# Unsplit products for six input units, and layer norm and sample softmax ahead of the prompt's head rounds

### What is the reference?

```
h = x + 0.5 * rmsnorm(swiglu(rmsnorm(x)))                    # feed-forward 1
a = rmsnorm(h) @ w_in                                        # conv | pool | q | k | v | qi | ki | wi
q, k, qi, ki = rope(q), rope(k), rope(qi), rope(ki)
y_c = silu(layernorm(causal_conv31(glu(a_conv)))) @ conv_pw
y_p = (windowed means of a_pool - a_pool) @ pool_w * pool_scale
score = sum over index heads of wi * relu(qi . ki / 8)
y_a = softmax(q . k / 8 over the top-k positions by score) . v
      # prompt: k = 64; sample: k = 256 of 1024 cached + 1 new
h = h + rmsnorm([y_c | y_p | y_a] @ w_out)
h = h + 0.5 * rmsnorm(swiglu(rmsnorm(h)))                    # feed-forward 2
```

### What was edited?

1. Units 9 to 14 (`DIRECT`) are no longer split. GpSimd writes `x_all` = h times the gain, unrounded, and TensorE multiplies the raw weights with it in plain float32, one product instead of three passes. Their raw slots come free when TensorE is done with them.
2. Rotary products: VectorE makes two scaled copies from PSUM (by rstd*cos and rstd*sin), TensorE adds the first (identity matrix) and the permuted second in one accumulation, ScalarE copies the result out. Before, TensorE permuted and VectorE did three operations more.
3. `vx` (first values) lies over `x_hi` and `x_lo`. With units 9 to 14 off those tiles its loads start after unit 8 and not after unit 14.
4. The layer norm, the sample's scores and its softmax come ahead of and between the prompt's head rounds on all engines; the last four `top8` and the second batch of keys move with them; PSUM banks are dealt anew.
5. The SiLU after the layer norm is made of a tanh: c/2 * (1 + tanh(c/2)), and the square root precedes the exponentials.

```diff
+DIRECT = range(U_MIX + 9, U_MIX + 15)
...
     sync:
-                if not isinstance(i, int) or n >= RAW:
+                if n % UNITS - RAW in DIRECT:
+                    sp.wait_ge(sem["unit_done"], FIRST["unit_done"] + n - RAW + 1)
+                elif not isinstance(i, int) or n >= RAW:
...
-                sp.wait_ge(sem["unit_done"], at_layer(L, "unit_done", U_MIX + N_IN - 1))
-                first_values(L, 0, places)
+                sp.wait_ge(sem["unit_done"], at_layer(L, "unit_done", DIRECT.start))
+                for q in range(2):
+                    read(2 * q)
+                    first_values(L, q, places)
...
     scalar:
+                def rope(x, bank):
+                    ropes[0] += 1
+                    act.wait_ge(sem["perm"], at_layer(L, "perm", ropes[0]))
+                    act.activation(x, PS[:, bank, 0:NT], ACT.Copy).then_inc(sem["rope"], 1)
...
-                for m in range(12, 18):
-                    split(L, u0 + m)
+                for j in range(4):
+                    if j < 3:
+                        split(L, u0 + 15 + j)
+                    rope(aq[:, j, :], 2)
...
     vector:
-                def rope(x, bank, own=None):
-                    tt(tmp, PS[:, bank, 0:NT], con[:, C_SIN:C_SIN + NT], AL.mult)
-                    b = step(L, tt(x, x if own is None else own, con[:, C_COS:C_COS + NT], AL.mult))
-                    after(L, b)
-                    tt(x, x, tmp, AL.add).then_inc(sem["rope"], 1)
+                def products(m, also=()):
+                    src = PS[:, 6 if m == 2 else m % 2, 0:NT]
+                    chunk(m, *also, *((part[:, slot, i, :], src, (1.0, turn[:, i, :])) for i in range(2)))
...
-                split(L, u0 + 12)
-                plain(10, aq[:, 1, :])
-                rope(aq[:, 0, :], 2)
+                products(10)
                 digit(1)
                 count(2)
...
-                masked(0)
+                ts(half_ln[:, :], pars[:, LNG:LNG + 4], 0.5, None, AL.mult).then_inc(sem["c_half"], 1)
                 above()
-                masked(1)
-                norm(0)
                 ranked = equals()
-                norm(1)
-                masked(2)
+                top8()
+                top8()
+                (centre the conv output: c_cent)
                 selected = chosen(ranked)
-                heads_out(0)
-                norm(2)
-                masked(3)
-                heads_out(1)
-                norm(3)
-                heads_out(2)
-                heads_out(3)
-                (c_cent; sample scores, softmax; reciprocal and layer norm)
+                (bias for the prompt; sample scores and maximum)
+                masked(0)
+                (sample softmax scaled: p_snorm, dg)
+                masked(1)
+                norm(0)
+                (reciprocal, layer norm: c_norm)
+                masked(2)
+                norm(1)
+                heads_out(0)
+                (silu product)
+                masked(3)
+                norm(2)
+                ...
+                norm(3)
...
     tensor:
+                def whole(m):
+                    raw_ready(pe, L, u0 + m)
+                    pe.wait_ge(sem["x_all"], at_layer(L, "x_all", KD))
+                    pe.wait_ge(sem["chunk"], at_layer(L, "chunk", m - 1))
+                    for k in range(KD):
+                        ins = pe.matmul(PS[:, m % 2, 0:NT], raw[:, (u0 + m) % RAW, col(k)], x_all[:, k, :],
+                                        start=(k == 0), stop=(k == KD - 1))
+                    ins.then_inc(sem["unit_done"], 1)
...
-                    return pe.matmul(PS[:, bank, 0:NT], con[:, which:which + 128], x, start=True, stop=True)
+                    for i, which in enumerate((own, other)):
+                        ins = pe.matmul(PS[:, bank, 0:NT], con[:, which:which + 128], part[:, slot, i, :],
+                                        start=(i == 0), stop=(i == 1))
...
+                keys(0); taps(0, 2); digit(6); taps(2, 2); digit(7); taps(4, 4); fold(); scores(0)
+                (conv sums c_sum, c_var); keys(1); (s_s); scores(1); (transposes of psm: p_st)
+                softmax_t(0); scores(2); values(0); mixed(0); values(1)
+                softmax_t(1); scores(3); mixed(1); softmax_t(2); (o_st); (unit 15, conv)
+                mixed(2); (unit 15, pool); softmax_t(3); mixed(3)
...
     gpsimd:
+                for i, d in enumerate(ORDER):
+                    pool.wait_ge(sem["h_new"], at_layer(L, "h_new", i + 1))
+                    pool.tensor_tensor(x_all[:, d, :], h[:, d, :],
+                                       pars[:, PREM + d:PREM + d + 1].to_broadcast([128, NT]), AL.mult).then_inc(sem["x_all"], 1)
...
-                pool.wait_ge(sem["unit_done"], at_layer(L, "unit_done", U_MIX + N_IN - 1))
+                pool.wait_ge(sem["unit_done"], at_layer(L, "unit_done", DIRECT.start))
                 (loads of the other first values)
```

More of the change, by code:

```diff
@@ L151, in build @@
         stp = place("stp", [128, 2, NB, PB + 1], F32)
+        turn = place("turn", [128, 2, NT], F32, s_heads)
+        part = place("part", [128, 2, 2, NT], F32, s_heads)
+        assert s_heads[0] <= s1[0]
+        x_all = place("x_all", [128, KD, NT], F32, s_whole)
         qi = place("qi", [128, 2, NT], F32, s1)
@@ L306, in _ @@
                 end = L * UNITS + U_MIX + 21
-                for n in range(n, end):
+                for n in range(n, L * UNITS + DIRECT.stop):
                     unit(n)
-                    if n >= end - 6:
-                        read((1, 3, 5, 7, 0, 2)[n - end + 6])
-                sp.wait_ge(sem["unit_done"], at_layer(L, "unit_done", U_MIX + N_IN - 1))
-                first_values(L, 0, places)
+                sp.wait_ge(sem["unit_done"], at_layer(L, "unit_done", DIRECT.start))
+                for q in range(2):
+                    read(2 * q)
+                    first_values(L, q, places)
+                for n in range(L * UNITS + DIRECT.stop, end):
+                    unit(n)
+                    if n < end - 2:
+                        read((1, 3, 5, 7)[n - end + 6])
                 for q in range(KV):
                     batch(kT, L, q, places[2 * q + 1], "k_used", q + 1)
-                first_values(L, 1, places)
                 for q in range(KV):
@@ L340, in split_free, with split @@
         def split_free(e, L, u, i=0):
-            e.wait_ge(sem["unit_done"], at_layer(L, "unit_done", i * RAW + (u - SPLIT + 1)))
+            back = SPLIT + (len(DIRECT) if u in range(DIRECT.stop, DIRECT.stop + SPLIT) else 0)
+            e.wait_ge(sem["unit_done"], at_layer(L, "unit_done", i * RAW + (u - back + 1)))
         @block.scalar
         def _(act):
-            def split(L, u, i=0, first=False):
+            def split(L, u, i=0):
                 raw_ready(act, L, u, i)
-                if not first:
-                    split_free(act, L, u, i)
-                act.activation(w_hi[:, u % SPLIT, :], raw[:, u % RAW, :], ACT.Copy).then_inc(sem["w_hi"], 1)
+                split_free(act, L, u, i)
+                act.activation(w_hi[:, u % SPLIT, :], raw[:, u % RAW, :], ACT.Copy) \
+                    .then_inc(sem["w_hi"], 1 + (len(DIRECT) if u == DIRECT.stop else 0))
             def warm(i, func):
@@ L421, in tanh @@
                     act.activation(cg[:, c, :], cg[:, c, :], ACT.Tanh, scale=0.5).then_inc(sem["tanh"], 1)
-                for m in range(3, 7):
+                ropes = [0]
+                def rope(x, bank):
+                    ropes[0] += 1
+                    act.wait_ge(sem["perm"], at_layer(L, "perm", ropes[0]))
+                    act.activation(x, PS[:, bank, 0:NT], ACT.Copy).then_inc(sem["rope"], 1)
+                for m in range(3, 6):
                     split(L, u0 + m)
+                rope(qi[:, 0, :], 2)
+                rope(qi[:, 1, :], 3)
+                split(L, u0 + 6)
+                rope(ki[:, :], 4)
                 tanh(0)
@@ L442, in mixer @@
                 act.activation(X[:, PAST:], PS[:, 6, 0:1], ACT.Copy).then_inc(sem["idx_x"], 1)
-                split(L, u0 + 10)
-                split(L, u0 + 11)
+                rope(ak[:, :], 2)
                 act.wait_ge(sem["v_t"], at_layer(L, "v_t", 1))
@@ L474, in exps, with heads_in @@
                     ins.then_inc(sem["p_exp"], 1)
[L476 to L479, removed]
+                def heads_in(j):
                     for a in range(2):
@@ L488, in mixer @@
[L488 to L494, removed]
@@ L499, in mixer @@
+                for k, bank in enumerate((0, 4)):
+                    ins = act.activation(pTs[:, 4 * k:4 * k + 4, :].rearrange("p c (q r) -> p c q r", q=4),
+                                         PS[:, bank, :].rearrange("p (c q x) -> p c q x", c=4, q=4)[:, :, :, 0:16],
+                                         ACT.Copy)
+                ins.then_inc(sem["p_stc"], 1)
+                exps(1)
+                heads_in(0)
+                heads_hi(0)
```

(161 more changed lines are left out.)

158 lines of the change are left out of this document (74 added, 84 removed).

### What did one profiled run look like?

How to read it: one execution, slowest core, us unless ns; L and a number is a source line. 1 busy time by engine, 2 the same in 40 slices (tenths; PEclk the granted TensorE clock), 3 DMA queues, 4 the chain that set the end, 5 groups by cost and what they waited for, 6 DMA issues and landing times.

```text
span 1204.8 us, 28977 instructions
## 1 busy us (share of the span) xinstructions
PE 1104.7 (92%) x9500; PEld 1044.8 (87%) x9500; DVE 774.2 (64%) x1244; ACT 541.6 (45%) x866; POOL 209.2 (17%) x233
## 2 busy tenths in 40 slices
PE   5999999978679999999989999999786799999997
PEld 4999999867348899999989999998663699999996
DVE  3766644789954766664466666457998466666546
ACT  4444434532345544443454444345223555444436
POOL 3211100210510312110031111011215021211002
PEclk9999999998869999999999999999896799999999
DMA  7454566343454355555435456553425434555551
GB/s 248 170 202 174 194 230 226 113 132 103 94 141 138 105 175 185 181 186 181 158 91 195 175 197 225 204 192 113 127 80 116 131 123 158 177 188 177 188 175 39
DMA packets 92302, 192.96 MB, mean 160 GB/s; under 512 B 12338, under 2 KB 50418, under 8 KB 92098
## 3 DMA queue, kind: packets, MB, share of 16 engines
q1 hardware_dynamic: 89730, 187.44, 46.9%
q0 software_dynamic: 2496, 4.55, 1.6%
HBM read 189.35 MB, written 2.59 MB: 159 GB/s over the span
## 4 chain that ended last, share of the span: by engine, by line
PE 47%; issue 39%; DVE 5%; POOL 3%; ACT 2%; POOLq 2%; DMA 1%; DVEq 0%; SPq 0%; ACTq 0%
PE PS L1001 14%; PE PS L1002 14%; PE PS L1003 14%; PE PS L1035 2%; DVE w_lo L556 1%; POOLq L1453 1%; PE PS L1047 1%; PE PS L1050 1%; PE PS L1046 1%; POOL h L1412 1%; ACT w_hi L351 1%; DVE wk L680 1%; POOL vx L1454 1%; DMA raw<-in_wts 1%; DVE wk L691 0%
## 5 line engine op out<-in xcount | busy, mean ns | idle before, releaser
L556 DVE TENSOR_TENSOR w_lo<-raw,w_hi 128x1024 fp32r<-128x1024 f32 x312 | 413.2, 1324 | 315.3 <-ACT w_hi L351 312.9
L1001 PE MATMUL PS<-x_hi,w_hi 128*128 128x264 f32 x1552 | 448.7, 289 | 10.5 <-DVE w_lo L556 10.5
L351 ACT ACTIVATE w_hi<-raw 128x1024 fp32r<-128x1024 f32 x312 | 328.3, 1055 | 267.5 <-PE PS L1003 264.3
L1002 PE MATMUL PS<-x_lo,w_hi 128*128 128x264 f32 x1552 | 445.0, 287 | 0.0
L1003 PE MATMUL PS<-x_hi,w_lo 128*128 128x264 f32 x1552 | 444.7, 287 | 0.0
L1001 PEld LDWEIGHTS PS<-x_hi,w_hi 128*128 128x128 f32 x1552 | 297.6, 192 | 11.7 <-DVE w_lo L556 11.3
L1002 PEld LDWEIGHTS PS<-x_lo,w_hi 128*128 128x128 f32 x1552 | 297.7, 192 | 0.1
L1003 PEld LDWEIGHTS PS<-x_hi,w_lo 128*128 128x128 f32 x1552 | 296.1, 191 | 0.0
L1001 PE MATMUL PS<-h_hi,w_hi 128*128 (+1 forms) x832 | 237.3, 285 | 3.4 <-issue 3.0
L1003 PE MATMUL PS<-h_hi,w_lo 128*128 (+1 forms) x832 | 237.1, 285 | 0.0
L1002 PE MATMUL PS<-h_lo,w_hi 128*128 (+1 forms) x832 | 236.4, 284 | 0.0
(11 more groups left out here) (262 smaller groups left out, 981.8 us busy)
## 6 DMA issues: line engine op xcount, KB each, us to landing
raw<-in_wts SPq DMA_DIRECT2D x315, 512.0 KB, 3.8
kv<-in_kT SPq DMA_DIRECT2D x128, 64.0 KB, 2.0
kx<-in_kxT SPq DMA_DIRECT2D x128, 32.0 KB, 2.1
kv<-in_vC SPq DMA_DIRECT2D x64, 64.0 KB, 1.9
vx<-in_vC SPq DMA_DIRECT2D x32, 64.0 KB, 2.7
vx<-in_vC POOLq DMA_DIRECT2D x32, 64.0 KB, 2.2
h<-in_xT SPq DMA_DIRECT2D x1, 1056.0 KB, 4.9
out_yT<-h SPq DMA_DIRECT2D x8, 132.0 KB, 1.8
```

Of the source, the lines that this page charges most:

```text
L351: act.activation(w_hi[:, u % SPLIT, :], raw[:, u % RAW, :], ACT.Copy).then_inc(sem["w_hi"], 1)
L556: tt(w_lo[:, u % SPLIT, :], raw[:, u % RAW, :], w_hi[:, u % SPLIT, :].bitcast(F32), AL.subtract).then_inc(sem["w_lo"], 1)
L1001: pe.matmul(out, w_hi[:, w, cols], hi, start=start, stop=False)
L1002: pe.matmul(out, w_hi[:, w, cols], lo, start=False, stop=False)
```

### How long did it take before?

| | value |
|---|---|
| median of 3 runs | 1207.03 us |
| profiled execution, its own time | 1206.3 us |
| its span | 1204.8 us |
| TensorE busy | 1104.7 us (92%) |
| VectorE busy | 774.2 us (64%) |
| ScalarE busy | 541.6 us (45%) |
| GpSimd busy | 209.2 us (17%) |
| split on VectorE (L556) | 312 of 1324 ns mean |
| split on ScalarE (L351) | 312 of 1055 ns mean |

### What was predicted before the run?

VectorE was taken to set the pace from 255 to 300 us, and a chain of waits from 325 to 361. Per layer 6 + 11 - 3 = 14 us, twice 28, so 1207 - 28 = 1179 us, range 1163 to 1196.

### Did it help?

The kernel now needs 0.87% more time.

The changed kernel takes 1216.18 us (median of four, 1215.73 to 1218.22), the kernel before 1206.55 us on the same chip (four, 1205.79 to 1207.75). The ratio is 1.0087, with a 95% interval of 1.0071 to 1.0102. The profiled execution of the changed kernel took 1218.22 us, its span is 1216.7 us.

What follows compares the result with a forecast made beforehand.

Steps and rivals of the forecast that it cites:

- VectorE sets the pace from 255 to 300 us: First layer's token mixing: VectorE is busy 41.71 of 45 us there; about 13 us of its work is removed.
- A round becomes about 4.6 us on TensorE: Token mixing: a round of unit, rotation and digit, about 4.8 us on VectorE, becomes about 4.6 on TensorE.
- Two splits and a rotation ahead of the rounds: Before the rounds: these make up most of the 6 us counted from about 13 us removed from VectorE.
- 3 us of new costs: Per layer: about 1 us of TensorE rotations before 250, and 2 us for GpSimd products that may lengthen the first splits.
- The reordered tail wins 11 us a layer: From 300 to 361 us: layer norm and sample softmax fill head-round gaps, removing 11 of 15 idle us.
- The strongest way to a slower kernel: In-order queues wait on each other, gaps return larger, TensorE keeps 7 us a layer extra: about 1215 us; slower 0.06.

### Why was the prediction wrong?

The prediction was 1179 us, 28 below the kernel before; measured was 1216.18, 9.6 above it. The main cause of the slower kernel is the order of ScalarE's queue in the unit rounds: the 0.37 us copy that ends a query's rotation stands behind the split of unit 15, whose weights are loaded only after sixteen loads of first values, and TensorE waits 6.1 us for it in the first layer and 5.3 in the second. With nothing but the copies put ahead of the splits the kernel took 1205.80 us, 10.4 less, level with the kernel before (0.9995 of it, 0.9975 to 1.0015). A second cause, of nearly the same size, is where the two stores of the pool state fall: with them left out as well the kernel took 1195.34 us, another 10.5 less, while leaving them out made the kernel before only 2.5 us faster (1202.93), so some 8 us of it come with the new order. The steps of the prediction that failed are two: it took the five unit rounds at 4.6 us each instead of 4.8, without any wait (a fall of about 1 us a layer, where they grew by 11.0 and 12.8), and it had no term at all for the stretch with the convolution taps (which grew by 3.4 and 9.6).

Point by point:

- **VectorE sets the pace from 255 to 300 us, and is relieved by some 13 us.** Right: its busy time there fell from 41.71 to 27.91 us. But this is work, not path. The rounds (each a weight unit, a query rotation and a digit of the threshold search) took 22.4 us a layer before and were forecast to take about 1 us less; they took 33.5 and 35.2.
- **A round becomes about 4.6 us on TensorE.** The price was right: with the copies put first, a steady round of a plain unit, a doubled rotation and a digit takes 4.67 us (3.64, 0.89 and 0.14). What failed was taking five such rounds, and nothing else, as the whole, and 4.8 us for each round before. In the first layer the rounds before took 6.1, 3.6, 4.7, 4.8 and 3.3 us; with the copies first they took 6.4, 4.7, 4.7, 4.7 and 5.2, and 2.4 us more passed until the sample keys: 28.1 for 22.5. The two middle rounds that had been at VectorE's pace gained 0.1 us each; the second had already been at 3.6 and now costs TensorE 4.7. In the last, TensorE waits 1.24 us for a digit count (VectorE had waited 4.08 us for ScalarE's rounding of unit 15, which now comes last), and then 2.04 us until VectorE has placed the sample's queries; before, the taps followed at once and filled that time. The slow first round is not new: its unit ran at a mean granted clock of 0.69 with the copies first and of 0.53 in the kernel before, both in part at the lower level of 1.2 GHz. In all the rounds took 5.6 and 7.1 us more a layer than before even with the copies first.
- **Two splits and a rotation ahead of the rounds are worth most of 6 us, and 3 us of new costs come off.** About right: the opening to the first digit fell by 2.8 and 3.2 us, where about 5 of the 6, less the 3, had been counted for it. The early rotations and whatever else is new there make the first index scores start 1.7 us later from the opening (246.01 - 217.10 = 28.9 us before, 248.58 - 217.94 = 30.6 after).
- **The reordered tail wins 11 us a layer.** Right: from the first scores to the closing sums it takes 65.2 and 68.6 us for 76.4, so 11.1 and 7.8 less; with the copies first and the stores left out, 65.0 and 65.2. No run takes the reordering alone, so that it earned this, and not the smaller work beside it, is argued.
- **The stretch with the taps was not in the sum at all.** It grew by 3.4 and 9.6 us. The new order puts the second key batch and the stores of the pool state beside the taps. With the key batch issued only after the taps, the waits of TensorE in the taps stayed (taps of 15.1 and 16.9 us for 15.3 and 19.1); with the stores issued behind the taps they shrank (12.2 and 11.9). So the stores lengthen the taps.
- **The strongest way to a slower kernel** was named as in-order queues that wait on each other, with rotations through ScalarE first among them, at about 1215 us. The first of these happened, though its odds were put at 6 in 100. That the time came within 1.2 us of the 1215 is partly luck: about half of the loss came from the stores, which were not among the causes named, and the gaps of the tail, which the 1215 had coming back larger, shrank as hoped.

The terms close. With copies first and stores out, a layer's mixer takes 167.5 and 166.0 us against 172.4 before: 4.8 and 6.3 saved. Together that is 11, and the run took 1195.34 for 1205.43 of the kernel before beside it, 10 less. So even with both causes away the gain is 10 us and not 28 (7.6 against the kernel before with its stores left out too). The rest is mainly the rounds (7.0 and 5.7 us a layer longer in that run, where 1 less was forecast), and 2.4 us more a layer in the stretch with the taps.

Why the stores hurt is known only in part. They read the pool state from rows of 15 numbers, 60 bytes. For some 8 us behind them key loads are slow: with the stores moved behind the taps they took 6.0 us to land, without the stores 2.1, and in the taps the DMA share is 1.07 at 87 GB/s for 0.35 at 98. The stores' own packets are few, 80 a layer, none of which is of a row's size in the profile, and they make up 5 to 6% of the engines' time beside the taps; the rest of the share is the key loads' packets, which take about 55 ns each on average beside the stores and 27 without (estimates from share and number of packets). The Trainium skill, in DMA: Bandwidth & Descriptors, "Why small descriptors are slow (HBM only)", counts a fixed overhead for every packet, which weighs most on small ones. No run here shows that this is at work, and it would not say why the transfers of other queues slow down for 8 us; the size of the rows and the target of the stores were never varied.

Why TensorE stops in the taps stays open. It runs 128 of these products, each with its weight load, in 2.76 us there, and waits for no semaphore that the profile shows. The Trainium skill, in Runtime: NRT & Kernel Launch, "Instruction fetch mechanics", says that each sequencer fetches its next instructions through a DMA queue of its own, and the trace has such queues, with 3 packets of 16 KB in one of them beside the taps. The trace doesn't settle whether TensorE waits for one of them: they take 0.9 to 1.7 us each with the stores beside them and 0.9 to 1.3 without. One wait of the changed kernel, 1.66 us up to 912.11 in the second layer, lies over such a packet (910.22 to 911.90), but others don't: with the key loads held back TensorE waited 1.35 us up to 317.03, though the last such packet had ended at 315.03 and the DMA engines moved nothing from 316 to 318. So in that run TensorE waited without a busy DMA engine; that the stores are behind the waits is shown for most of them, not for all (one of 0.86 us stays without the stores and one of 1.26 with the stores behind the taps), and how they act is not known.

### What carries over to other kernels?

Before an operation is moved to another engine's queue, read what stands ahead of it there and when the data of that lands: a 0.37 us copy behind a split that waits for a load costs what the load is late; here that was 6.1 and 5.3 us, and putting the copies first gave back 10.4. When a reordering brings stretches of many short instructions or urgent loads together with strided stores of small rows, price those stores by where they fall and not by their bytes: leaving out 135 KB a layer gave 2.5 us in the old order and 10.5 in the new. Before a share of busy DMA engines is called the cause of a wait, look at a run in which the share is gone. And a stretch whose neighbours change needs a line in the sum even if its own instructions don't change.

### What did the hardware show that was not expected?

- With two stores of the pool state (15 KB and 120 KB as the profile lists them) and key loads under way together, the DMA share stays at about 1 for some 8 us at 82 to 87 GB/s, in the kernel before as well as in the changed one. Key loads of 64 KB that were issued in such a time landed in 6.7 us in the kernel before and in 6.0 with the stores moved behind the taps, and in about 2 outside; for the changed kernel itself the view has no landing times there. With the stores and no key loads the share was 0.06.
- TensorE had issue waits of up to 2.1 us in a run of short products behind the stores (with the copies put first), of up to 1.35 there with the DMA share near nothing (first layer, key batch held back), and of at most 0.86 with the stores left out.
- With the copies put first the runs spread from 1201.80 to 1211.02 us, where the changed kernel's spread from 1215.73 to 1218.22. The three fastest had a mean granted clock of 0.976 to 0.979, the slowest of 0.967; what sets the clock in a run was not tried.
